# Expert blocks of 64 rows in plain float32 on both column halves of TensorE

## What was changed

A block has 64 rows. Its gate and up products are plain float32 on the unsplit weights: the up product writes PSUM partitions 0 to 63 and the gate product partitions 64 to 127, and they alternate; the two halves of the down product's columns do the same. So there are no high and low parts. The weights are still copied out of the raw buffers, three halves of an expert by ScalarE and three by VectorE, and the raw buffers are there twice, for even and odd experts. One gather fetches the rows of two blocks. The down product runs one block behind, the result rows are copied by VectorE, and a block is scattered as 128 half rows. Not shown are the wider routing tables (`NBMAX` goes from 48 to 64 blocks) and the places of buffers.

```diff
-BLK = 128
+BLK = 64
 NBMAX = NE + 2 * TOK // BLK
+NR = TOK // BLK + 1
+HD = D // 2
...
-        wraw = nc.alloc_sbuf_tensor_at("expert_raw", [P, UN, 2048], F32, offset=wraw_at)
         assert r5.at <= wraw_at
+        SET0 = (wraw_at - raw_at) // 4
+        assert UN * 2048 <= SET0
+        wraw = nc.alloc_sbuf_tensor_at("expert_raw", [P, SET0 + UN * 2048], F32, offset=raw_at)
...
+        USED = (0, 2, 1, 3, 4, 5)
+
+        def raw_half(base, u):
+            return wraw[:, base + 2048 * SLOT[u]:base + 2048 * SLOT[u] + 2048]
...
-            sp.dma_start(wraw[:, SLOT[u]].rearrange("p (k n) -> p k n", k=(2 if u >= 4 else 4)),
+            sp.dma_start(raw_half(0 if odd else SET0, u).rearrange("p (k n) -> p k n", k=(2 if u >= 4 else 4)),
                          src[bass.ds(e, 1), u % 2].rearrange("o p k n -> (o p) k n")).then_inc(s_ui[u], 16)
...
-        weh = ra("expert_hi", [P, UN, 2048], F32R)
-        rows_at = ra.at
...
+        wx = ra("expert_weights", [P, UN, 2048])
+        xT = ra("block_T", [P, KD, P])
+        sil = ra("silu_gate", [BLK, DE])
+        hid = ra("hidden", [BLK, DE])
+        hT = ra("hidden_T", [P, 4, BLK])
+        yb = ra("block_out", [P, HD])
         r7 = Region(r1_at, wraw_at)
-        xg = r7("block_rows", [P, 2, D])
-        yb = r7("block_out", [P, D])
+        xg = r7("block_rows", [P, D])
...
+        def raw_base(eng, b):
+
+            if isinstance(b, int) and b == 0:
+                return SET0
+            return eng.value_load(blk[0:1, 2, bass.ds(b, 1)], min_val=0, max_val=SET0)
+
+        def copy_half(eng, copy, u, b):
+
+            with if_fresh(eng, b):
+                e = expert_of(eng, b)
+                base = raw_base(eng, b)
+                eng.wait_ge(s_ui[u], 16 * e + 16)
+                if u < 4 and later(b, 1):
+                    eng.wait_ge(s_gu, 2 * b - 1 + u % 2)
+                if u >= 4 and later(b, 1):
+                    eng.wait_ge(s_dn, 2 * b - 1 + u % 2)
+                src = raw_half(base, u) if isinstance(base, int) else wraw[:, bass.ds(base + 2048 * SLOT[u], 2048)]
+                copy(wx[:, u], src).then_inc(s_uc[u], 1)
...
-                def load(e, halves):
-                    for u in halves:
...
+                sp.wait_ge(s_tb, 2)
                 sp.wait_ge(s_xg, 16)
-                load(1, range(1, 2))
-                for u in range(4, UN):
...
+                for u in USED[4:]:
+                    load_half(sp, u, 0, 0)
+                for u in USED[4:]:
+                    sp.wait_ge(s_ui[u], 16)
+                    load_half(sp, u, 1, 1)
+
+                copied, landed = sp.alloc_register("awaited_copies"), sp.alloc_register("awaited_bytes")
+
+                def load(e, odd):
+                    sp.reg_mov(copied, e - 1)
+                    sp.reg_mov(landed, 16 * e)
+                    for u in USED:
+                        sp.wait_ge(s_uc[u], 1)
+                        sp.wait_ge(s_uc[u], copied)
+                        sp.wait_ge(s_ui[u], 32)
+                        sp.wait_ge(s_ui[u], landed)
+                        load_half(sp, u, e, odd)
+                with sp.Fori(2, NE - 1, 2) as e:
+                    load(e, 0)
+                    load(e + 1, 1)
...
+                def fetch(ap):
+                    pool.indirect_dma_start(xg[:], None, h2_d[:, :], bass.IndirectOffsetOnAxis(ap=ap, axis=0),
                                             bounds_check=TOK - 1, oob_is_err=False).then_inc(s_xg, 16)
+
+                def gather(b):
+                    pool.reg_mov(count, b + 3)
+                    pool.wait_ge(s_xT, 4)
+                    pool.wait_ge(s_xT, count)
+                    nc.gpsimd.tensor_copy(idx[:], tab[:, bass.ds(b + 3, 1)]).then_inc(s_ix, 2)
+                    pool.reg_mov(count, b + 1)
+                    pool.wait_ge(s_ix, 2)
+                    pool.wait_ge(s_ix, count)
+                    fetch(idx[:])
 
                 def scatter(b):
                     if later(b, 1):
                         pool.wait_ge(s_yo, 16 * b)
-                    nc.gpsimd.tensor_copy(odx[:], tab[:, bass.ds(b + NBMAX, 1)]).then_inc(s_ox, 1)
+                    nc.gpsimd.tensor_copy(odx[:], tab[:, bass.ds(b + OUT_AT, 1)]).then_inc(s_ox, 1)
                     pool.reg_mov(count, b + 1)
                     pool.wait_ge(s_ox, 1)
                     pool.wait_ge(s_ox, count)
-                    pool.reg_mov(count, 2 * b + 2)
-                    pool.wait_ge(s_ox, 1)
                     pool.wait_ge(s_y, count)
-                    pool.indirect_dma_start(ys_d[:, :], bass.IndirectOffsetOnAxis(ap=odx[:], axis=0),
-                                            yb[:], None, bounds_check=2 * TOK - 1,
+                    pool.indirect_dma_start(ys_halves, bass.IndirectOffsetOnAxis(ap=odx[:], axis=0),
+                                            yb[:], None, bounds_check=4 * TOK - 1,
                                             oob_is_err=False).then_inc(s_yo, 16)
...
-                def body(b, even, odd):
-                    gather(b + 1, 1 - odd)
-                    if later(b, 2):
-                        scatter(b - 2)
-                gather(0, 0)
+                def body(b, odd):
+                    if odd:
+                        gather(b)
+                    if later(b, 1):
+                        scatter(b - 1)
+                fetch(tab[:, 0:1])
+                pool.wait_ge(s_xT, 2)
+                fetch(tab[:, 2:3])
...
-                def split_hi(m, b):
-
...
+                copy_half(act, nc.scalar.copy, 0, 0)
+                copy_half(act, nc.scalar.copy, 1, 0)
...
                 def silu(b):
-                    act.wait_ge(s_um[0], 2 * b + 2)
+                    act.wait_ge(s_gu, 2 * b + 2)
                     if later(b, 1):
                         act.wait_ge(s_hd, b)
-                    nc.scalar.activation(sil[:], bank(0), ACT.Silu).then_inc(s_si, 1)
-
-                def rows_hi(b):
+                    nc.scalar.activation(sil[:], psum[BLK:P, 0, :], ACT.Silu).then_inc(s_si, 1)
+
+                def rows_copied(b):
                     act.wait_ge(s_xT, b + 1)
-                    for half in range(2):
-                        nc.scalar.copy(xTh[:, 4 * half:4 * half + 4].rearrange("p k q -> p (k q)"),
-                                       bank(2 + half)).then_inc(s_xh, 1)
-
-                def hidden_hi(b):
+                    nc.scalar.copy(xT[:, 0:4].rearrange("p k q -> p (k q)"), bank(2)).then_inc(s_xc[0], 2)
+
+                def hidden_copied(b):
                     act.wait_ge(s_hT7, b + 1)
-                    nc.scalar.copy(hTh[:].rearrange("p k q -> p (k q)"), bank(4)).then_inc(s_th, 1)
-
-                def out_rows(b):
-                    act.wait_ge(s_um[2], 2 * b + 2)
+                    nc.scalar.copy(hT[:].rearrange("p k q -> p (k q)"), bank(4)[:, 0:4 * BLK]).then_inc(s_hc, 1)
+
+                def body(b, odd):
                     if later(b, 1):
-                        act.wait_ge(s_yo, 16 * b)
-                    for half in range(2):
-                        nc.scalar.copy(yb[:, 512 * half:512 * half + 512], bank(5 + half)).then_inc(s_y, 1)
-
-                def body(b, even, odd):
+                        copy_half(act, nc.scalar.copy, 0, b)
+                        silu(b - 1)
+                    if not odd:
+                        rows_copied(b)
                     if later(b, 1):
-                        split_hi(0, b)
-                        silu(b - 1)
...
+                        copy_half(act, nc.scalar.copy, 1, b)
+                        hidden_copied(b - 1)
+                        copy_half(act, nc.scalar.copy, 4, b - 1)
...
-                def split_lo(m, b):
-                    with if_fresh(dve, b):
...
                 def hidden(b):
                     dve.wait_ge(s_si, b + 1)
-                    dve.wait_ge(s_um[1], 2 * b + 2)
                     if later(b, 1):
                         dve.wait_ge(s_hT7, b)
-                    nc.vector.tensor_tensor(hid[:], bank(1), sil[:], ALU.mult).then_inc(s_hd, 1)
-
...
+                    nc.vector.tensor_tensor(hid[:], psum[0:BLK, 0, :], sil[:], ALU.mult).then_inc(s_hd, 1)
...
+                def rows_copied(b):
+                    dve.wait_ge(s_xT, b + 2)
+                    nc.vector.tensor_copy(xT[:, 4:8].rearrange("p k q -> p (k q)"), bank(3)).then_inc(s_xc[1], 2)
+
+                def out_rows(b):
+                    dve.wait_ge(s_dn, 2 * b + 2)
+                    dve.wait_ge(s_ox, b + 1)
+                    nc.vector.tensor_copy(yb[:], bank(5)).then_inc(s_y, 1)
...
+                    set_ = btf[:, 2, :]
+                    link(V.tensor_copy(blk[:, 2, :], owner))
+                    link(V.tensor_scalar(blk[:, 2, :], blk[:, 2, :], 1, None, ALU.bitwise_and))
+                    link(V.tensor_scalar(set_, blk[:, 2, :], -float(SET0), float(SET0), ALU.mult, ALU.add))
                     V.tensor_copy(blk[:], btf[:]).then_inc(s_bt, 1)
```

(254 more changed lines are left out.)

83 lines of the change are left out of this document (21 added, 62 removed).

## The computation

```python
D_MODEL, N_EXPERTS, TOP_K, D_EXPERT = 1024, 32, 2, 512
...
def grouped_expert_ffn(hf, expert_ids, gates, w_gate, w_up, w_down):
    ...
    def expert_block(args):
        xb, e = args
        hid = jax.nn.silu(xb @ w_gate[e]) * (xb @ w_up[e])
        return hid @ w_down[e]
    ...
    return jnp.zeros((T, D), hf.dtype).at[stok].add(ys[dest] * sg[:, None].astype(hf.dtype))
...
    x = x + merged @ w_o
    x = x + hierarchical_moe(rms_norm(x, norm2_g), ...)
```

## Baseline

| what | value |
|---|---|
| time, median of 3 runs | 1571.7 us (1571.58 to 1572.14) |
| span of the profiled execution | 1571.1 us |
| TensorE (PE) busy | 1516.7 us, 97% |
| VectorE (DVE) busy | 942.6 us, 60% |
| ScalarE (ACT) busy | 805.3 us, 51% |
| GpSimd (POOL) busy | 356.2 us, 23% |
| casts of weight halves, ScalarE | 190 of 1903 ns |
| subtractions of weight halves, VectorE | 190 of 2288 ns |
| weight loads of the experts | 192 of 1,024 KB |
| moved by DMA | 329.99 MB, mean 210 GB/s |

### Profiler output for the unedited kernel

One profiled execution on the slowest core, in us unless ns is written; L12 is line 12 of the kernel. 1 busy time (PEld: TensorE's weight loads), 2 busy tenths in 40 slices (PEclk: granted clock), 3 DMA queues, 4 the chain that ended last, 5 costly groups with the idle time before them and its releaser, 6 DMA issues.

```text
span 1571.1 us, 26976 instructions
## 1 busy us (share of the span) xinstructions
PE 1516.7 (97%) x9227; PEld 1341.4 (85%) x9228; DVE 942.6 (60%) x1171; ACT 805.3 (51%) x1059; POOL 356.2 (23%) x396
## 2 busy tenths in 40 slices
PE   7999999999999999998999899999999999999986
PEld 7998998899999899997886788888888888888864
DVE  6325324522335336284665799898986686678957
ACT  5128315612922222353223387888866575678843
POOL 0550082055042000000000253323322222223210
PEclk9999999999999999999999899999999999999998
DMA  6221311222162663573531699999997696699958
GB/s 221 72 66 41 95 52 52 78 85 82 49 217 89 183 116 119 192 225 93 191 130 56 221 371 381 373 379 376 383 390 242 246 386 240 249 363 366 380 228 326
DMA packets 166405, 329.99 MB, mean 210 GB/s; under 512 B 18063, under 2 KB 63417, under 8 KB 165817
## 3 DMA queue, kind: packets, MB, share of 16 engines
q1 hardware_dynamic: 152456, 300.21, 54.4%
q0 software_dynamic: 11568, 20.28, 4.2%
q10 hardware_dynamic: 2304, 8.46, 1.4%
HBM read 300.27 MB, written 49.97 MB: 223 GB/s over the span
## 4 chain that ended last, share of the span: by engine, by line
PE 49%; DVE 2%; ACT 1%; DMA 1%; issue 1%; ACTq 0%; POOLq 0%; DVEq 0%
PE psum L2239 24%; PE psum L2271 12%; PE psum L2136 7%; PE psum L2222 2%; PE psum L2130 1%; PE psum L2248 1%; PE psum L2159 1%; PE psum L2147 0%; DVE expert_lo L2023 0%; DMA expert_rows<-block_out,block_out_rows 0%; DMA expert_raw<-in_w_down_dram 0%; DMA block_rows<-moe_input,slot_table 0%; DVE first_rows L2115 0%; DVE first_rows L2112 0%; ACT square_junk L1878 0%
## 5 line engine op out<-in xcount | busy, mean ns | idle before, releaser
L2023 DVE TENSOR_TENSOR expert_lo<-expert_raw,expert_hi 128x2048 fp32r<-128x2048 f32 x190 | 425.0, 2288 | 73.8 <-ACT expert_hi L1811 73.7
L1811 ACT CAST expert_hi<-expert_raw 128x2048 fp32r<-128x2048 f32 x190 | 350.7, 1903 | 33.8 <-issue 16.7
L719 PE MATMUL psum<-w_hi,h_T_hi 128*128 128x256 f32 (+1 forms) x792 | 228.6, 289 | 3.1 <-DVE h_T_lo L579 2.4
L2239 PE MATMUL psum<-expert_hi,block_T_hi 128*128 128x512 f32 x576 | 228.1, 396 | 2.4 <-DVE block_T_lo L2036 2.4
L2239 PE MATMUL psum<-expert_hi,block_T_lo 128*128 128x512 f32 x576 | 225.3, 391 | 0.0
L2239 PE MATMUL psum<-expert_lo,block_T_hi 128*128 128x512 f32 x576 | 224.7, 390 | 0.0
L719 PE MATMUL psum<-w_hi,h_T_lo 128*128 128x256 f32 (+1 forms) x792 | 221.9, 280 | 0.0
L719 PE MATMUL psum<-w_lo,h_T_hi 128*128 128x256 f32 (+1 forms) x792 | 221.9, 280 | 0.0
L719 PEld LDWEIGHTS psum<-w_hi,h_T_hi 128*128 128x128 f32 (+1 forms) x792 | 140.1, 177 | 10.3 <-issue 4.5
L719 PEld LDWEIGHTS psum<-w_lo,h_T_hi 128*128 128x128 f32 (+1 forms) x792 | 140.3, 177 | 2.4
L719 PEld LDWEIGHTS psum<-w_hi,h_T_lo 128*128 128x128 f32 (+1 forms) x792 | 140.2, 177 | 2.5
(11 more groups left out here) (305 smaller groups left out, 2834.4 us busy)
## 6 DMA issues: line engine op xcount, KB each, us to landing
expert_raw<-in_w_gate_dram SPq DMA_DIRECT2D x64, 1024.0 KB, 9.9
expert_raw<-in_w_up_dram SPq DMA_DIRECT2D x64, 1024.0 KB, 8.5
expert_raw<-in_w_down_dram SPq DMA_DIRECT2D x64, 1024.0 KB, 9.3
w_raw<-in_w_in_dram SPq DMA_DIRECT2D x21, 1024.0 KB, 6.4
gate_logits<-gate_logits_out ACTq DMA_DIRECT2D x16, 516.0 KB, 2.6
gate_logits_even<-gate_logits SPq DMA_DIRECT2D x8, 516.0 KB, 4.3
gate_logits_odd<-gate_logits SPq DMA_DIRECT2D x8, 516.0 KB, 4.4
x_in<-in_x_prompt_dram SPq DMA_DIRECT2D x8, 512.0 KB, 5.0
```

The costliest lines, as they stand in the source:

```text
L719: m = nc.tensor.matmul(dst, st, mv, start=(k == 0 and n == 0), stop=(k == KD - 1 and n == 2))
L1811: nc.scalar.copy(weh[:, u], wraw[:, SLOT[u]]).then_inc(s_uh[m], 1)
L2023: nc.vector.tensor_tensor(wel[:, u], wraw[:, SLOT[u]], weh[:, u].bitcast(F32), ALU.subtract).then_inc(s_ul[m], 1)
L2239: m = nc.tensor.matmul(bank(m_), x_, w_, start=(u == 0 and k == 0 and i == 0), stop=(u == 1 and k == 3 and i == 2))
```

## Measured

Change in run time: -1.0%.

The kernel after takes 1556.4 us (median of 4 runs, 1554.86 to 1559.62) against 1571.92 us before (4 runs, 1571.58 to 1572.69). The ratio is 0.990, with a 95% interval of 0.9886 to 0.9914: about 15.5 us faster, where 34 were forecast.

A forecast was written before the change was run, and what follows sets the result against it. TensorE and transfers, about 550 us each, were to limit the expert stage in turn: 590 to 595 us, 35 less. Routing tables (some 4 us more) and the shorter last block about cancel, giving 1538 us, range 1495 to 1590.

The forecast's parts named there:

- That two products on the two 64-column halves overlap: Expert stage, gate, up and down products: a pair of 512-column products on both halves should cost about 0.86 us.
- The number and the price of blocks: Expert stage on TensorE: about 48 or 49 blocks of about 11.3 us, about 550 us.
- The demand of the transfers: Expert stage: 201 MB of weights less what is loaded ahead, and some 17 MB of rows, about 550 us at 380 GB/s.
- How far two sets of raw weight buffers even out the alternation of cheap and expensive experts: Expert stage: two sets even out only about one or two experts, so 590 to 595 us, 35 us less.
- That ScalarE and VectorE were not the limit and their relief brings nothing: Expert stage, weight copies: dropping the subtractions relieves two engines that were not the limit; no gain was counted.
- Routing tables of 64 instead of 48 blocks: Routing: the wider tables cost some 4 us.
- The shorter last block: End of the kernel: gives back about as much as the wider routing tables cost, some 4 us.
- The strongest way to the other side: Expert stage: halves don't overlap at 512 columns, block 20.6 us, stage 1000, kernel about 1960 us; any slowdown had 0.14.

## Looking back

### Why the prediction was too optimistic

The forecast was a gain of 34 us, to 1538; measured was a gain of 15.5, to 1556.4. The direction held, the size did not. The main cause of the measured outcome: blocks of 64 rows cut TensorE's work in the expert stage from 627 us to about 557, but TensorE then loses 59 us to waiting for weights (some 42 us idle, some 17 us in slower products at a lower granted clock), and the stage takes 616 us. An expert with one block gives TensorE 11.4 us of work where its weights need 16.5 us of transfers, and such experts stand together at the beginning and at the end, with the experts of several blocks in the middle. With the loads cut to half their bytes the kernel took 1501.0 us; with the full loads and an order of experts in which the two kinds alternate it took 1512.0 us. The same reordering of the kernel before, where the smallest expert gives TensorE 17.7 us of work, took 1575.4 us against 1572.6, so it is the pairing with the cheaper blocks that makes the order count.

Step by step:

- That two products on the two 64-column halves overlap: held. Eight products of 128 columns had shown it in the kernel before (1.02 us where one after the other they would take 1.72); with 512 columns a product starts every 0.43 us, where a full-width one takes 0.86. "TensorEngine Tiling (Array Packing)" of the Trainium skill, under Theoretical Speedup, gives up to 2x for a dimension of at most 64, and the trace agrees: 0.86 against 0.43. "FP8 and Floating Point Precision" of the Trainium skill, under TensorE Precision Notes, counts four passes through the array for true float32. One plain float32 product of 512 columns takes 0.86 us here and one float32r product of the kernel before 0.23 us (starts at 1120.17 and 1120.40), a factor of 3.8, in line with it.
- The number and the price of blocks (48 or 49 of 11.3 us, about 550 us): held, a little low. There are 49, of 11.4 us, and the stage without the waiting is 616 - 59 = 557 us.
- The demand of the transfers (weights and rows, 550 us at 380 GB/s): a little high. The stage moved 207 MB, and in the stretches in which TensorE waited for them the transfers ran at 390 to 396 GB/s, so 525 us.
- How far two sets of raw weight buffers even out the alternation of cheap and expensive experts (590 to 595 us for the stage, so some 43 us above the 550 of products): this is the term that was mis-sized. The waiting was 59 us and the stage 616 us. Of the 23 us by which the stage was forecast too short, some 17 are this term and the rest is the products; the start and the end of the kernel (below) came out some 6 us shorter than forecast, so the total missed by 18. The idea was right, but the size was a guess: the number of blocks of each expert was never set against its place in the order. Each expert with one block takes 16.5 - 11.4 = 5 us more of transfers than of products. At the beginning, before the loads had got ahead, nine blocks in a row paid for this with 40 us (889 to 1032 us). Near the end, after TensorE had long been the slower side, five experts with six blocks passed without a wait (up to 1451 us) and only the last three blocks waited, 11 us. Nor can the transfers use the middle, where they ran at 287 of 395 GB/s for 297 us.
- That ScalarE and VectorE were not the limit and their relief brings nothing: held; a copy took 1.90 us on ScalarE and 1.23 us on VectorE, and before the copies these engines waited 106 and 147 us for the transfers of gate and up weights.
- Routing tables of 64 instead of 48 blocks (4 us more): missed by 7 us. The first gate product started 2.9 us earlier (881.0 against 883.9). The products that place the rows grew from 48 to 64 columns and took 5.7 us instead of 5.2; but the first rows were transposed 1.7 us earlier, and without a low part there were 1.4 us from there to the first gate product, not 2.6. The shorter last block gave about 2 us, where 4 were forecast: from the last gate product to the first load of results for the final sums there are 20.6 us, where there were 22.5.
- The strongest way to the other side, column halves that don't overlap (1960 us, or 1944 by its own sum of 1572 - 628 + 1000), did not happen. The one that was near is another: with one set of raw buffers the same blocks take 1655.7 us, 83 us slower than the kernel before. So the second set, of which the forecast only said that it evens out an expert or two, is worth 99 us and is what makes the change a gain at all.

### What to carry to other kernels

When a change brings an engine's time below that of the transfers beside it, compare the two per item and in order of time, not as sums: over each run of items that the buffers can't bridge, the time is near that of the slower of the two, and these runs add up. Where sizes vary, spread the expensive items among the cheap ones; here that was worth 44 us for one permuted matrix. And a faster block needs a second set of buffers, so that a load need not wait for the copy of the expert just before; here that was worth 99 us. More than two sets were not tried.

### What the runs showed of the hardware

- Plain float32 products that alternate between the two column halves run at twice the rate also at 512 columns, into one PSUM bank (partitions 0 to 63 and 64 to 127): 0.43 us each, in the products of gate and up as in those of down.
- The granted clock of TensorE was lower where it waited for weights: 0.88 on average from 889 to 1032 us (busy 114 of 143 us), between the levels 1.2 and 2.4 GHz, and 1.00 from 1154 to 1451 us, where it was always busy. With one raw set it was 0.81 where the waits were longest (busy 110 of 171 us), 1.00 where TensorE was always busy, and 0.90 over the stage:

```profile
896.00:1067.00 171.00, 110.38 (x448) 40.70 (x448) 40.55 (x43) 54.67 (x45) 15.28 (x23) 0.81 0.83 304
1225.00:1450.00 225.00, 225.00 (x1103) 79.44 (x1099) 60.38 (x71) 67.71 (x71) 42.80 (x58) 1.00 0.71 256
896.00:1600.00 704.00, 586.69 (x2672) 210.85 (x2674) 189.79 (x212) 232.47 (x212) 101.20 (x142) 0.90 0.81 296
```

  "TensorE: Matmul & The Clock Gate" of the Trainium skill, under What's actually happening, says that activity releases the throttle; the windows agree, 1.00 where it is busy and less where it waits. In the first stretch the chain of waits is made of transfers (930 to 1000 us), so the slower products there took their time mainly out of the idle time.
- The transfers of weights and rows reached 390 to 396 GB/s where TensorE waited for them, and 375 GB/s in the kernel before (1000 to 1100 us). A load of 1 MB took 13.9 to 16.2 us from issue to landing (medians of down, gate and up weights over the kernel), where before it was 8.5 to 9.9. Six loads come in 16.5 us there, so an estimate from these numbers is that five or six were on their way at once: the longer landing time was a sign of more loads in the queue, not of less bandwidth.
